# Moving row conversions, weight splits, the value copy and the query preparation in the order of three engines of a decoder step

### What is the reference?

```python
def mla_sample(q_nope, q_pe, latent_new, k_pe_new, cache_lat, cache_kpe, page_table, layer, w_ukv, k_nope_norm):
    def one(args):
        pages, qn, qp, lat_new, kp_new = args
        lat = jnp.concatenate([cache_lat[layer, pages].reshape(past, KV_LORA), lat_new], axis=0)
        kp = jnp.concatenate([cache_kpe[layer, pages].reshape(past, QK_ROPE), kp_new], axis=0)
        k_nope, v = expand_kv(lat, w_ukv, k_nope_norm)   # rms_norm of the keys per head
        return attend(qn, qp, k_nope, kp, v, mask)       # softmax over all positions
    return lax.map(one, (page_table, q_nope, q_pe, latent_new, k_pe_new)).reshape(bsz, t, MLA_HEADS * V_HEAD)

# in trunk_layer, z = rms_norm(x) @ w_in
proj = jnp.einsum('btnc,ncd->btnd', jnp.stack([y_rg, y_at, y_cm], axis=2), lp['w_branch'])
gates = jax.nn.sigmoid(g.reshape(bsz, t, N_BRANCH, D_MODEL))
x = x + jnp.sum(gates * proj, axis=2) @ lp['w_out']
```

### Which lines change?

GpSimd prepares the queries of the next sequence in the fourth chunk of a sequence (c == 3) instead of the seventh. In the tail, ScalarE converts the second row pair of the last sequence right behind the first, and the pairs 2 to 7 behind the split ahead of them instead of in front of it. On VectorE, one split goes ahead of `copy_values` and one ahead of `normalise`. No operation is added or taken away.

```diff
@@ gpsimd, sequence @@
                     if values:
                         rows_lo(b - 2, c)
-                    if c == 6 and not last and not (isinstance(b, int) and b == 0):
+                    if c == 3 and not last and not (isinstance(b, int) and b == 0):
                         pool.wait_ge(pk_mm.sem, pk_mm.at(l, b * NPG))
                         pool.sem_inc(waits_passed, 1)
                         queries(b + 1, 1 - par)
@@ scalar, pages_end_and_first_round @@
             seq_exp(l, b, 1)
-            for j in (4, 5):
+            for j in (4, 5, 6):
                 gate(l, 0, j)
                 split(l, U_D + j + 3)
-                page_rows_hi(l, b, j - 4)
-            for j in (6, 7, 8):
+                if j == 4:
+                    page_rows_hi(l, b, 0)
+                    page_rows_hi(l, b, 1)
+            for j in (7, 8, 9):
+                page_rows_hi(l, b, 2 * j - 12)
+                page_rows_hi(l, b, 2 * j - 11)
                 gate(l, 0, j)
-                page_rows_hi(l, b, 2 * j - 10)
-                page_rows_hi(l, b, 2 * j - 9)
                 split(l, U_D + j + 3)
-            gate(l, 0, 9)
-            split(l, U_D + 12)
             for j in (10, 11):
@@ vector, pages_end_and_first_round @@
             gate(l, 0, 4)
+            split(l, U_D + 7)
             copy_values(l, b - 1)
-            split(l, U_D + 7)
             gate(l, 0, 5)
@@
             gate(l, 0, 10)
+            split(l, U_D + 13)
             normalise(l, b, 4)
-            split(l, U_D + 13)
             gate(l, 0, 11)
```

### What does the profiler show before the change?

The page is one execution under the profiler, slowest core; times in us unless marked ns, Lnnn a source line. Parts: engine busy times, 40 slices in busy tenths (PEclk is TensorE's granted clock), DMA queues, the critical chain, the costliest instruction groups (busy, mean ns, idle before and its releaser), DMA issues.

```text
span 1588.8 us, 33213 instructions
## 1 busy us (share of the span) xinstructions
PE 1561.2 (98%) x10860; PEld 1517.2 (95%) x10860; DVE 1068.5 (67%) x1622; ACT 884.9 (56%) x1612; POOL 518.8 (33%) x659
## 2 busy tenths in 40 slices
PE   8999999999999999999999999999999999999999
PEld 7977999999999999999999789999999999999999
DVE  6787777777664766664376777777775648666633
ACT  5786676767534444443357766766764345444432
POOL 4732377776600000000058213777667001000000
PEclk9999999999999999999999999999999999999999
DMA  7331465553545444444454224655535444544443
GB/s 274 120 108 53 138 183 167 163 161 108 185 133 157 148 146 147 153 152 146 145 191 138 71 70 137 197 154 166 165 111 173 146 151 152 147 147 146 150 153 112
DMA packets 114690, 232.90 MB, mean 147 GB/s; under 512 B 12881, under 2 KB 78706, under 8 KB 114450
## 3 DMA queue, kind: packets, MB, share of 16 engines
q1 hardware_dynamic: 112178, 223.13, 45.3%
q0 software_dynamic: 2400, 8.36, 1.5%
HBM read 228.98 MB, written 2.46 MB: 146 GB/s over the span
## 4 chain that ended last, share of the span: by engine, by line
PE 87%; ACT 5%; DVE 3%; issue 1%; DVEq 1%; ACTq 1%; DMA 0%; POOL 0%; SPq 0%; POOLq 0%
PE PS L804 52%; PE PS L1049 26%; PE PS L1082 2%; PE PS L1083 2%; ACT w_hi L1299 1%; DVE w_lo L1747 1%; PE PS L1044 1%; DVEq L1741 1%; ACT tmp L1299 1%; PE PS L989 0%; PE PS L988 0%; ACT r_hi L1299 0%; ACTq L1489 0%; ACT tr L1299 0%; ACT ksq L1299 0%
## 5 line engine op out<-in xcount | busy, mean ns | idle before, releaser
L1747 DVE TENSOR_TENSOR w_lo<-raw,w_hi 128x1024 fp32r<-128x1024 f32 x258 | 328.2, 1273 | 223.5 <-ACT w_hi L1299 220.3
L1299 ACT ACTIVATE w_hi<-raw 128x1024 fp32r<-128x1024 f32 x258 | 272.0, 1057 | 346.3 <-PE PS L804 331.9
L804 PE MATMUL PS<-h_hi,w_hi 128*128 128x320 f32 x1360 | 426.5, 314 | 9.3 <-DVE h_lo L1774 8.6
L804 PE MATMUL PS<-h_hi,w_lo 128*128 128x320 f32 x1360 | 421.5, 310 | 0.0
L804 PE MATMUL PS<-h_lo,w_hi 128*128 128x320 f32 x1360 | 421.4, 310 | 0.0
L804 PEld LDWEIGHTS PS<-h_hi,w_hi 128*128 128x128 f32 x1360 | 256.5, 189 | 12.4 <-issue 7.7
L804 PEld LDWEIGHTS PS<-h_lo,w_hi 128*128 128x128 f32 x1360 | 256.6, 189 | 1.0
L804 PEld LDWEIGHTS PS<-h_hi,w_lo 128*128 128x128 f32 x1360 | 256.3, 188 | 0.0
L1049 PE MATMUL PS<-comb_hi,lt_hi 128*128 128x288 f32 x1024 | 240.0, 315 | 0.0
L1299 ACT ACTIVATE ksqp<-PS 128x512 f32<-128x512 f32 x256 | 153.2, 598 | 154.4 <-PE PS L1049 152.1
L2089 DVE TENSOR_REDUCE kss<-ksqp 128x8 f32<-128x512 f32 x256 | 174.3, 682 | 91.1 <-ACT ksqp L1299 90.0
(11 more groups left out here) (317 smaller groups left out, 2658.5 us busy)
## 6 DMA issues: line engine op xcount, KB each, us to landing
raw<-in_stream SPq DMA_DIRECT2D x258, 512.0 KB, 3.5
tpage<-in_tcache SPq DMA_DIRECT2D x256, 192.0 KB, 2.4
rrow<-in_rcache SPq DMA_DIRECT2D x256, 128.0 KB, 2.5
x<-in_xT SPq DMA_DIRECT2D x2, 640.0 KB, 5.5
sbias<-in_sbias POOLq DMA_DIRECT2D x2, 640.0 KB, 6.2
out_yT<-x SPq DMA_DIRECT2D x4, 320.0 KB, 2.2
const<-in_consts SPq DMA_DIRECT2D x1, 1088.0 KB
wgate<-in_wgate POOLq DMA_DIRECT2D x2, 512.0 KB, 4.3
```

The source lines that it names most:

```text
L804: done = mm(out, w[:, slot, c], a, start=first and n == 0 and m == 0, stop=last and n == len(pairs) - 1 and m == 2)
L1299: return nc.scalar.activation(out, in_, func, **kw)
L1747: V.tensor_tensor(w_lo[:, s, :], raw[:, s, :], f(w_hi[:, s, :]), ALU.subtract).then_inc(lo_done.sem, 1)
```

### What were the times without the change?

| | |
|---|---|
| median of 3 runs | 1591.57 us (1590.65 to 1593.57) |
| profiled execution | 1590.65 us, span 1588.8 us |
| granted clock of TensorE over the span | 1.00 |
| TensorE busy | 1561.2 us, 98% |
| VectorE, ScalarE, GpSimd busy | 67%, 56%, 33% |
| chain that ended last | TensorE 87%, ScalarE 5%, VectorE 3% |

### Faster or slower?

The edit cost 0.53% of the run time.

| | before | after |
|---|---|---|
| median | 1591.65 us (8 runs) | 1599.58 us (8 runs, 1597.34 to 1601.91) |
| ratio | 1 | 1.0053, 95% interval 1.0040 to 1.0066 |
| profiled execution, its span | 1590.65 us, 1588.8 us | 1601.49 us, 1599.7 us |
| granted clock of TensorE over the span | 1.000 | 0.997 |

The change costs 7.9 us by the two medians (8.4 us by the ratio), outside the forecast range. The profiled execution of after is one of the longer ones: the mean granted clock over its span, its recorded clock, is 0.997. Of 17 recorded executions of the changed kernel, ten have a clock of 0.996 or 0.997 and take 1600.9 to 1603.8 us, and seven have 0.999 or 1.0 and take 1597.3 to 1599.9 us. The median of eight falls between four executions at 1597.3 to 1598.2 us and four at 1600.9 to 1601.9 us, so it is the time of neither kind.

The account below looks back on a forecast made before the run. TensorE, busy 98% of the span, was taken as the bound; per layer 1.85 us lost minus 1.1 us gained is 0.75 us slower, twice 1.5 us, giving 1593.2 us, range 1589.8 to 1597.0.

Parts of the forecast that it names:

- That the query preparation just fits: Page stage, GpSimd: 1.2 us of queries moved up make lt_hi end at 249.2, before TensorE begins at 249.37.
- That the copied values come about 1.85 us late: Tail, VectorE: with the split first, the olat copy ends at about 421.9, so TensorE waits about 1.85 us per layer.
- That the wait for r_lo of 1.15 us goes, and smaller ones stay in other places: Tail, GpSimd: r_lo starts at about 422.6, removing TensorE's 1.15 us wait; 0.30 us may stay elsewhere; 1.1 us gained per layer.
- That this nets 0.75 us a layer: Tail: 1.85 us of new waiting minus 1.1 us gained, 0.75 us slower per layer, 1.5 us for two.
- What a stop of 1.8 us costs: Tail, TensorE waiting for olat: entered in the sum as about 1.85 us per layer, with nothing added behind it.
- The strongest way to the other side: Tail: copy not held up, or lost time made good; both r_lo waits go, 1588.7 us; no chance of its own stated.

### Why was the prediction wrong?

The change costs 7.9 us (ratio 1.0053), and it has two causes. The larger of the losses that stand in every execution comes from GpSimd's query preparation, moved from the seventh to the fourth chunk of a sequence: alone it took the kernel from 1591.47 to 1597.42 us, 4.8 us at equal recorded clock (the mean granted clock of an execution). The other is VectorE's split in front of the value copy, which makes TensorE wait and, in many executions, then run at half clock: the change without its query part took 1597.9 us. The forecast was 1593.2 us (its sum gives 1593.1), from 1589.8 to 1597.0.

- *That the query preparation just fits.* This step failed, and it was the largest. The prediction let GpSimd's lt_hi subtraction, which TensorE needs for its next page, end at 249.2 us (its own rows add up to 249.0), 0.17 us before TensorE begins that page, and put nothing into the sum. In the trace of the change TensorE lost 0.30 to 0.36 us in four sequences of a layer and 1.20 us in the first sequence with values, 2.5 us a layer, 5.0 us in all. The margin was mis-sized three times. TensorE starts 0.23 us after the subtraction ends (0.10 us in the first sequence with values), which was not counted. The probability split behind the queries took 1.00 instead of 0.74 us, and the cast ahead of it 0.53 instead of 0.40 us. And one sequence was taken to stand for all. In the first one with values, sequence 2, the subtraction had not waited for ScalarE before, so no wait took up the queries, and it had ended 0.62 us ahead of TensorE instead of 1.06 us; the queries and the cast were slower there too (comb_lo 1.05 us, the cast 0.86 us, against 0.60 and 0.53 us in sequence 3). With the queries one chunk further down, where GpSimd had been waiting for ScalarE, the kernel took 1591.22 us against 1591.47: no loss.
- *That the copied values come about 1.85 us late.* Right. VectorE's split waits for ScalarE, the copy stands behind it, and TensorE waited 1.77 us in each layer, beginning 1.94 us later than before.
- *That the wait for r_lo of 1.15 us goes, and smaller ones stay in other places.* Right. The step was -1.31 us; waits of up to 0.3 us remained at other row pairs.
- *That this nets 0.75 us a layer.* Right for the waits alone: -1.31 + 0.16 + 0.44 - 0.29 - 0.52 + 0.33 + 1.94 = 0.75 us. In the one traced layer that has the stop and no fall of the clock behind it, TensorE was 0.89 us later after the tail.
- *What a stop of 1.8 us costs.* The prediction priced it at its own length. This step failed too: behind the stop the granted clock fell from 1.00 to 0.50, and the 24 matmuls of the next gate took 5.14 instead of 3.61 us. The change without its query part took 1597.9 us; with twelve matmuls that nothing reads in place of the stop it took 1593.75 us, and the recorded clock went from 0.9965 to 0.9990 in the mean. So TensorE's standing still brought the clock down. The Trainium skill describes this on the page "TensorE: Matmul & The Clock Gate", section "What's actually happening": the clock has two levels, 1.2 and 2.4 GHz, and which one holds depends on how busy the array has been recently. The trace agrees on two levels: a granted clock of 1.00 or 0.50, with 0.147 or 0.267 us from start to start of the 320-column matmuls, a ratio of 1.8.
- *The strongest way to the other side,* that TensorE's lost time is made good because later operands are then ready: it did not happen. Nor does the gain come when the copy is not held up. With the copy back in front of the split, and the queries where they had been, the kernel took 1591.61 us: the r_lo wait was gone, and waits for the normalised values (0.42 us) and for another row pair (0.34 us) took its place.

The sum for the whole change: 5.0 us in the page stage and 1.5 to 1.8 us in the tail make 6.5 to 6.8 us. The executions with a recorded clock of 1.0 show just that: 1597.34 us in the median of three, against 1590.54 us for the kernel before, 6.8 us. The whole change with the stop filled measured 6.6 us (1597.95 against 1591.36). What lies above goes with the clock: of 17 executions of the change, the seven at 0.999 or 1.0 took 1597.9 us in the median and the ten at 0.996 or 0.997 took 1602.1 us. The 7.9 us are the distance to a median that falls between the two kinds.

What stays open: the two parts alone, 6.0 and 6.4 us, add up to more than the whole. Filling the stop gave back about 4 us in the change without its query part, but 1.6 us between the medians of the whole change, which the five executions of that run do not separate from zero. The recorded clock says that the drops are rarer in the whole change (mean 0.998 against 0.9965), not why.

The profiled execution of the changed kernel has one more drop, at 934 to 938 us, where the second layer's page stage begins. Its clock was 0.50 there, and the change moves nothing there. The kernel that differed only by ScalarE's order and one split of VectorE had such a drop at the same place in its trace, and no loss in its median (1591.61 us). So it is not counted as part of the cause; it adds 1.5 us to the 10.9 us by which the two single traces differ.

### What carries over to other kernels?

When work is moved up on an engine that looks two thirds idle, look at what stands right behind it in that engine's own list and when it is needed: a place where the engine waits for an input at least as long as the work takes is free (here 1.28 us in front of the seventh chunk's subtraction, for 1.2 us of queries), a place with a shorter wait ahead of work that is needed at once is not (here 0.50 us in front of the sixth chunk's). Measure the margin from the end of the producer to the start of the consumer, with its hand-over, and in the tightest repetition, not a typical one.

A new stop of a busy TensorE costs its length and possibly a stretch at half clock behind it. And a wait that is taken away gives nothing if the next operand is ready only when it was before: follow the next three or four waits before counting the gain.

### What did the runs show of the hardware?

A stop of 1.77 us, with TensorE busy before and behind it, was enough to bring the granted clock down to 0.50 in many executions, by their recorded clocks, but not each time: in the trace of the change without its query part it did so in the first layer and not in the second, after stops of 1.76 us in both. At half clock the gate of 24 matmuls took 1.5 us longer. Waits of 1.15 us at the same stage of the kernel before had no drop behind them in its trace.

Two engines slow each other. In the tail of the kernel before, VectorE's split of 128x1024 took 2.10 to 2.11 us where GpSimd's r_lo ran beside its first 1.0 us, and 1.22 us where GpSimd had ended; GpSimd's cast of 128x256, begun beside two of these splits, took 1.39 instead of 0.40 us. The Trainium skill says in "GPSIMD Engine Reference", section "1. Specifications", that GpSimd's interfaces to SBUF are shared with VectorE, with contention for VectorE instructions that have two SBUF inputs; the split has two, and these durations agree. In the changed kernel, with the split ahead of the rows on ScalarE, VectorE's splits of all 258 units take 323.2 us together instead of 328.2 us, and the first r_lo of a pair on GpSimd takes 1.62 instead of 1.19 us. With this order and the copy back in front, the kernel took 1591.61 us, so the 5 us of VectorE gain nothing.
